# The first mixture's outputs: gated in place, split into a rounded and a rest part, and brought to the tokens in rounded passes

## The diff under test

The first layer's mixture takes a form like the second's, for tokens and context alike:

- `spread` on VectorE now writes selection tiles of ones, rounded (`SMX_r`, `SMC_r`), and sums each row's gate into a column of `GC`: two instructions for each of the twelve tiles, where there was one.
- `gated` on VectorE multiplies a whole tile of outputs by its column of `GC`, in place. Ten of twelve tiles are gated behind experts 12, 13 and 15; the two that hold the last expert (`YSX` tile 7, `YSC` tile 3) come after it.
- For each feature column m, `rest_high` on ScalarE writes the column of all twelve tiles, rounded, to one of three buffers (`RHX`, `RHC`), and `rest_low` on VectorE writes into the tiles what is left. Column 0 goes in two parts: first without the two last tiles, then those.
- TensorE makes two rounded matmuls for each tile and feature column, one with the rest and one with the rounded part: 16 of 512 columns and 8 of 256 for each m.
- ScalarE and VectorE put the squares and the residual of column m among the rounding of column m + 3.

```diff
-        GC = small[:, 160:168]
+        GC = small[:, 160:172]
+        YSC_r = S(14336, 4, D, of=scr_r)
+        RHX = [S(off, 8, P, of=scr_r) for off in (19200, 20224, 21696)]
+        RHC = [S(off, 4, P, of=scr_r) for off in (5120, 5632, 18432)]
...
+        def gated(dve, j):
+            pre, n, ys, last = ("x", j, YSX, 2 * j + 1) if j < 8 else ("c", j - 8, YSC, 4 * (j - 8) + 3)
+            for step in (f"free.d{pre}0.{last}", f"free.pb0.{j if j < 8 else 'c' + str(j - 8)}"):
+                if later(dve, step):
+                    dve.wait_ge(*at(step))
+            did(V, dve.tensor_scalar(ys[:, n, :], ys[:, n, :], GC[:, j:j + 1], None, ALU.mult).then_inc(vector_done, 1), f"yg.{j}")
+
+        def parts_of(m):
+            return ((0, 7, 0, 3), (7, 8, 3, 4)) if m == 0 else ((0, 8, 0, 4),)
+
+        def rest_high(act, m):
+            o = slice(m * P, m * P + P)
+            for n, (x0, x1, c0, c1) in enumerate(parts_of(m)):
+                for step in [f"yg.{x1 - 1}", f"yg.{7 + c1}", "free.pb0.c3"] + ([f"mo0.{m - 3}.{TX}"] if m >= 3 else []):
+                    if later(act, step):
+                        act.wait_ge(*at(step))
+                did(A_, act.activation(RHX[m % 3][:, x0:x1, :], YSX[:, x0:x1, o], ACT.Copy).then_inc(scalar_done, 1))
+                did(A_, act.activation(RHC[m % 3][:, c0:c1, :], YSC[:, c0:c1, o], ACT.Copy).then_inc(scalar_done, 1), f"rh.{m}.{n}")
+
+        def rest_low(dve, m, n):
+            x0, x1, c0, c1 = parts_of(m)[n]
+            o = slice(m * P, m * P + P)
+            if later(dve, f"rh.{m}.{n}"):
+                dve.wait_ge(*at(f"rh.{m}.{n}"))
+            did(V, dve.tensor_tensor(YSX_r[:, x0:x1, o], YSX[:, x0:x1, o], RHX[m % 3][:, x0:x1, :].bitcast(F32), ALU.subtract).then_inc(vector_done, 1))
+            did(V, dve.tensor_tensor(YSC_r[:, c0:c1, o], YSC[:, c0:c1, o], RHC[m % 3][:, c0:c1, :].bitcast(F32), ALU.subtract).then_inc(vector_done, 1), f"rl.{m}.{n}")
...
+                for j in {12: (0, 1, 2), 13: (3, 4, 5), 15: (6, 8, 9, 10)}.get(e, ()) if i == 0 else ():
+                    gated(dve, j)
...
-            if later(pe, f"ys{i}"):
-                pe.wait_ge(*at(f"ys{i}"))
             for m in range(KT):
-                for s0, sn in segs:
-                    b = bank(pe, f"mo{i}.{m}.{s0}")
-                    ys, sm, nj, pre = (YSX, SMX, 8, "") if s0 == 0 else (YSC, SMC, 4, "c")
-                    for j in range(nj):
...
-                        ins = pe.matmul(b[:, 0:sn], ys[:, j, m * P:m * P + P], sm[:, j, :], start=j == 0, stop=j == nj - 1)
-                    did(T_, ins.then_inc(tensor_done, 1), f"mo{i}.{m}.{s0}")
+                bx, bc = bank(pe, f"mo0.{m}.0"), bank(pe, f"mo0.{m}.{TX}")
+                o = slice(m * P, m * P + P)
+                for n, (x0, x1, c0, c1) in enumerate(parts_of(m)):
+                    if later(pe, f"rl.{m}.{n}"):
+                        pe.wait_ge(*at(f"rl.{m}.{n}"))
+                    for j in range(x0, x1):
+                        pe.matmul(bx, YSX_r[:, j, o], SMX_r[:, j, :], start=j == 0, stop=False)
+                        ins = pe.matmul(bx, RHX[m % 3][:, j, :], SMX_r[:, j, :], start=False, stop=j == 7)
...
+                    for c in range(c0, c1):
+                        pe.matmul(bc[:, 0:TC], YSC_r[:, c, o], SMC_r[:, c, :], start=c == 0, stop=False)
+                        ins = pe.matmul(bc[:, 0:TC], RHC[m % 3][:, c, :], SMC_r[:, c, :], start=False, stop=c == 3)
+                did(T_, ins.then_inc(tensor_done, 1), f"mo0.{m}.{TX}")
...
+            for m in range(3):
+                rest_high(act, m)
+            for m in range(KT):
+                if m + 3 < KT:
+                    rest_high(act, m + 3)
+                residual_scalar(act, "mo0", SEGS, NEXT["moe0"], (m,))
...
-                    if i == 1:
-                        ab = AB[:, n % 2, 0:sn]
-                        did(V, dve.scalar_tensor_tensor(ab, t[:, 0:sn], col("iop", 0), ab, ALU.is_equal, ALU.mult,
-                                                        accum_out=GC[:, j:j + 1]).then_inc(vector_done, 1))
-                        did(V, dve.tensor_scalar(SMX_r[:, j, :], t[:, 0:sn], col("iop", 0), None, ALU.is_equal).then_inc(vector_done, 1), f"free.pb{i}.{j}")
-                        continue
-                    did(V, dve.scalar_tensor_tensor(sm[:, j, :], t[:, 0:sn], col("iop", 0 if pre == "" else 1),
-                                                    AB[:, n % 2, 0:sn], ALU.is_equal, ALU.mult).then_inc(vector_done, 1), f"free.pb{i}.{pre}{j}")
+                    ab = AB[:, n % 2, 0:sn]
+                    did(V, dve.scalar_tensor_tensor(ab, t[:, 0:sn], col("iop", row), ab, ALU.is_equal, ALU.mult,
+                                                    accum_out=GC[:, n:n + 1]).then_inc(vector_done, 1))
+                    did(V, dve.tensor_scalar(sm[:, j, :], t[:, 0:sn], col("iop", row), None, ALU.is_equal).then_inc(vector_done, 1), f"free.pb{i}.{pre}{j}")
...
+            rest_low(dve, 0, 0)
+            gated(dve, 7)
+            gated(dve, 11)
+            rest_low(dve, 0, 1)
+            rest_low(dve, 1, 0)
+            rest_low(dve, 2, 0)
+            for m in range(KT):
+                residual_vector(dve, "mo0", segs, (0, 1), NEXT["moe0"], (m,))
+                if m + 3 < KT:
+                    rest_low(dve, m + 3, 0)
```

More of the change, by code:

```diff
@@ L848, in build @@
         SMX_r = S(0, 8, TX, of=scr_r)
-        SMC = S(4096, 4, TC)
+        SMC_r = S(4096, 4, TC, of=scr_r)
         AB = S(5120, 2, 512)
@@ L1071, in experts_vector @@
                     spread(e - 12)
-                if i == 1:
-                    for j in {12: (0, 1), 13: (2, 3), 15: (4, 5, 6, 7)}.get(e, ()):
-                        gated_low(dve, j)
+                for j in {12: (0, 1), 13: (2, 3), 15: (4, 5, 6, 7)}.get(e, ()) if i == 1 else ():
+                    gated_low(dve, j)
+                for j in {12: (0, 1, 2), 13: (3, 4, 5), 15: (6, 8, 9, 10)}.get(e, ()) if i == 0 else ():
+                    gated(dve, j)
         def spread_items(i, part):
@@ L1148, in moe_tensor @@
                 return
-            if later(pe, f"ys{i}"):
-                pe.wait_ge(*at(f"ys{i}"))
             for m in range(KT):
-                for s0, sn in segs:
-                    b = bank(pe, f"mo{i}.{m}.{s0}")
-                    ys, sm, nj, pre = (YSX, SMX, 8, "") if s0 == 0 else (YSC, SMC, 4, "c")
-                    for j in range(nj):
-                        if later(pe, f"free.pb{i}.{pre}{j}"):
-                            pe.wait_ge(*at(f"free.pb{i}.{pre}{j}"))
-                        ins = pe.matmul(b[:, 0:sn], ys[:, j, m * P:m * P + P], sm[:, j, :], start=j == 0, stop=j == nj - 1)
-                    did(T_, ins.then_inc(tensor_done, 1), f"mo{i}.{m}.{s0}")
+                bx, bc = bank(pe, f"mo0.{m}.0"), bank(pe, f"mo0.{m}.{TX}")
[6 more added lines that the diff above has]
+                        ins = pe.matmul(bx, RHX[m % 3][:, j, :], SMX_r[:, j, :], start=False, stop=j == 7)
+                    if x1 == 8:
+                        did(T_, ins.then_inc(tensor_done, 1), f"mo0.{m}.0")
+                    for c in range(c0, c1):
+                        pe.matmul(bc[:, 0:TC], YSC_r[:, c, o], SMC_r[:, c, :], start=c == 0, stop=False)
+                        ins = pe.matmul(bc[:, 0:TC], RHC[m % 3][:, c, :], SMC_r[:, c, :], start=False, stop=c == 3)
+                did(T_, ins.then_inc(tensor_done, 1), f"mo0.{m}.{TX}")
         def moe_scalar(act, i):
@@ L1195, in moe_scalar @@
             experts_scalar(act, i, spread)
-            residual_scalar(act, f"mo{i}", moe_segs(i), NEXT[f"moe{i}"])
+            if i == 1:
+                residual_scalar(act, "mo1", XSEG, NEXT["moe1"])
+                return
+            for m in range(3):
[4 more added lines that the diff above has]
+                residual_scalar(act, "mo0", SEGS, NEXT["moe0"], (m,))
         def moe_vector(dve, i):
@@ L1272, in spread @@
                 for n, pre, j in spread_items(i, part):
-                    sn, sm = (TX, SMX) if pre == "" else (TC, SMC)
+                    sn, sm, row = (TX, SMX_r, 0) if pre == "" else (TC, SMC_r, 1)
                     t = tile(dve, f"pb{i}.{pre}{j}")
@@ L1276, in spread @@
                         dve.wait_ge(*at(f"free.ab{i}.{pre}{j}"))
-                    if i == 1:
-                        ab = AB[:, n % 2, 0:sn]
-                        did(V, dve.scalar_tensor_tensor(ab, t[:, 0:sn], col("iop", 0), ab, ALU.is_equal, ALU.mult,
-                                                        accum_out=GC[:, j:j + 1]).then_inc(vector_done, 1))
-                        did(V, dve.tensor_scalar(SMX_r[:, j, :], t[:, 0:sn], col("iop", 0), None, ALU.is_equal).then_inc(vector_done, 1), f"free.pb{i}.{j}")
-                        continue
-                    did(V, dve.scalar_tensor_tensor(sm[:, j, :], t[:, 0:sn], col("iop", 0 if pre == "" else 1),
```

(13 more changed lines are left out.)

## What the kernel has to compute

```python
def ec_moe(h, router, wg, wu, wd):
    cap = CAPACITY_FACTOR * t // N_EXPERTS
    aff = jax.nn.softmax((h @ router).astype(jnp.float32), axis=-1)
    gates, idx = lax.top_k(jnp.swapaxes(aff, 1, 2), cap)
    xs = jax.vmap(lambda hb, ib: hb[ib])(h, idx)
    hid = jax.nn.silu(jnp.einsum('becd,edf->becf', xs, wg)) * jnp.einsum('becd,edf->becf', xs, wu)
    ys = jnp.einsum('becf,efd->becd', hid, wd) * gates[..., None].astype(h.dtype)
    return jax.vmap(lambda ib, yb: jnp.zeros((t, d), h.dtype).at[ib.reshape(-1)].add(yb.reshape(-1, d)))(idx, ys)

x = x + g2x * ec_moe(hx, ...)
ctx = ctx + g2c * ec_moe(hc, ...)
```

## Where the time went without the edit

| what | value |
|---|---|
| median of 3 runs | 3802.98 us (3800.29 to 3806.8) |
| profiled execution, span from first to last instruction | 3806.2 us |
| TensorE busy | 3538.5 us, 93% of the span |
| VectorE, ScalarE busy | 1367.1 us (36%), 1025.2 us (27%) |
| share of TensorE in the chain that ended last | 77% |
| HBM read | 630.92 MB, 174 GB/s over the span |

### One profiled run, no edit

How to read it: one execution, slowest core, us unless ns; L and a number is a source line. 1 busy time by engine, 2 the same in 40 slices (tenths; PEclk the granted TensorE clock), 3 DMA queues, 4 the chain that set the end, 5 groups by cost and what they waited for, 6 DMA issues and landing times.

```text
span 3806.2 us, 63151 instructions
## 1 busy us (share of the span) xinstructions
PE 3538.5 (93%) x28236; PEld 2192.0 (58%) x28236; DVE 1367.1 (36%) x2462; ACT 1025.2 (27%) x1992; POOL 283.6 (7%) x242
## 2 busy tenths in 40 slices
PE   6989999999899999999778887899999999999998
PEld 4555344334457588888443332356568885647886
DVE  2242001001532267777440000255453435545343
ACT  3130111111342255545210001224232322423131
POOL 0010000000000234443100000000000000000000
PEclk9999999999799999999989999999999999999999
DMA  8246988984334344332429999831133222122320
GB/s 345 78 183 272 370 320 332 362 341 172 130 116 171 89 97 93 74 72 72 158 116 377 421 415 421 354 101 45 45 100 100 89 76 86 45 67 89 97 92 23
DMA packets 340511, 666.47 MB, mean 175 GB/s; under 512 B 156600, under 2 KB 250296, under 8 KB 284944
## 3 DMA queue, kind: packets, MB, share of 16 engines
q1 hardware_dynamic: 330128, 633.14, 46.0%
q10 hardware_dynamic: 6912, 18.88, 1.3%
q0 software_dynamic: 3200, 10.42, 0.8%
HBM read 630.92 MB, written 31.46 MB: 174 GB/s over the span
## 4 chain that ended last, share of the span: by engine, by line
PE 77%; DVE 8%; DMA 7%; ACT 3%; POOL 2%; issue 1%; SPq 0%; DVEq 0%; ACTq 0%; POOLq 0%
PE ps L952 13%; PE ps L957 5%; DMA ring<-in_moe_wu 4%; PE ps L627 4%; PE ps L2970 3%; PE ps L2954 3%; PE ps L2971 3%; PE ps L2953 3%; PE ps L2952 3%; PE ps L2969 3%; PE ps L2569 3%; PE ps L2675 3%; POOL ring L1732 2%; PE ps L2293 2%; PE ps L1360 2%; PE ps L1385 2%
## 5 line engine op out<-in xcount | busy, mean ns | idle before, releaser
L952 PE MATMUL ps<-ring,H 128*64 128x512 f32 x2016 | 483.0, 601 | 36.9 <-DMA ring<-in_moe_wu 32.4
L1061 DVE TENSOR_TENSOR scr<-ps,scr 128x512 f32<-128x512 f32 x32 | 22.1, 692 | 921.7 <-PE ps L957 516.4
L952 PEld LDWEIGHTS ps<-ring,H 128*64 128x64 f32 x2016 | 143.4, 137 | 321.5 <-issue 246.4
L952 PE MATMUL ps<-ring,scr 128*64 128x512 f32 x1016 | 246.3, 603 | 31.6 <-DMA ring<-in_moe_wd 27.9
L2934 DVE TENSOR_TENSOR ring_rounded<-ring,scr_rounded 128x2048 fp32r<-128x2048 f32 x64 | 146.7, 2293 | 218.7 <-ACT scr_rounded L2927 218.3
L2952 PE MATMUL ps<-scr_rounded,ring_rounded 128*128 128x512 f32 x512 | 203.6, 398 | 0.0
L2954 PE MATMUL ps<-scr_rounded 128*128 128x512 f32 x512 | 202.6, 396 | 0.0
L2971 PE MATMUL ps<-scr_rounded 128*128 128x512 f32 x512 | 202.4, 395 | 0.0
L2953 PE MATMUL ps<-H_rounded,scr_rounded 128*128 128x512 f32 x512 | 202.3, 395 | 0.0
L2969 PE MATMUL ps<-scr_rounded,ring_rounded 128*128 128x512 f32 x512 | 201.7, 394 | 0.0
L2927 ACT ACTIVATE scr_rounded<-ring 128x2048 fp32r<-128x2048 f32 x64 | 122.1, 1908 | 244.7 <-PE ps L2971 244.7
(11 more groups left out here) (479 smaller groups left out, 6239.4 us busy)
## 6 DMA issues: line engine op xcount, KB each, us to landing
ring<-in_moe_wu SPq DMA_DIRECT2D x128, 1024.0 KB, 8.5
ring<-in_moe_wd SPq DMA_DIRECT2D x127, 1024.0 KB, 9.2
ring<-in_moe_wg SPq DMA_DIRECT2D x124, 1024.0 KB, 8.3
ring<-in_mlp_w SPq DMA_DIRECT2D x64, 1024.0 KB, 5.4
ring<-in_ada_w SPq DMA_DIRECT2D x48, 1024.0 KB, 11.6
ring<-in_w_in SPq DMA_DIRECT2D x14, 1024.0 KB, 5.2
ring<-in_w_out SPq DMA_DIRECT2D x8, 1024.0 KB, 5.2
st_kka<-scr ACTq DMA_DIRECT2D x16, 384.0 KB, 3.5
```

The lines of the kernel that those rows point to most:

```text
L952: ins = pe.matmul(bx[64 * n:64 * n + 64, :], stat_x(k), w[:, k % 4, :], start=k == 0, stop=k == KT - 1)
```

## Measured

Faster: a run takes 0.67% less time than it did.

The changed kernel takes 3777.81 us (median of 4 runs, 3772.89 to 3779.69) against 3801.64 (4 runs): a ratio of 0.9933, 95% interval 0.9919 to 0.9947, or 20 to 31 us faster. The forecast was 3776, range 3767 to 3789.

A forecast was written before the change was run, and what follows sets the result against it. TensorE's column rate was taken to bound the stage. From the last copies, column 0 ends at 9.7 us, seven columns add 33.7, the last experts 0.5: 43.9 against 70.75, gain 27, so 3802.98 becomes 3776 us, range 3767 to 3789.

The forecast's parts named there:

- The columns: TensorE in the rewritten stage: 16 matmuls at 0.238 us and 8 at 0.126, 4.81 us per feature column, eight 38.5 us.
- The relay: Stage start: ScalarE rounds, VectorE subtracts; TensorE starts 3.1 us after the last copies, column 1 is ready at 8.8.
- The clock: Stage start: after 6.0 us without work, 3.5 us at half clock in column 0, which ends at 9.7 us.
- a sign of being wrong: Rewritten stage: granted clock under 1 beyond the first 7 us would show the forecast wrong.
- The last experts: Layer 0's last four experts: the second selection instruction moves TensorE by 0.5 us; bounds nothing and 2 us.
- Nothing given back: Behind the stage: transfers and tail take back none of the gain; 1.7 us allowed either way for the clock.
- Sum: Stage end after the last copies: 43.4 + 0.5 = 43.9 us against 70.75 before, a gain of 27 us.
- The clock at half through the stage: Rival: TensorE keeps 1.2 GHz through all eight columns, 77 us; 10 us slower, 3813; chance 0.02.
- The relay as the pace: Rival: rounding, rest and product run one after another, 8.4 us a column; 2 us faster at most, 3801; chance 0.04.
- No change: Outcome claimed if each column's rounding, rest and product ran in sequence: stage end at 69 us against 70.75; chance 0.04.
- The prediction's 5 us from a free buffer to a ready rest: Later columns: 1.7 + 1.9 us and VectorE's 1.2 us of adding, some 5 us; needed 9.6 us later.

The follow-up runs named there:

- busy experiment: Changed kernel plus six plain 128x512 matmuls, results unread, filling TensorE's wait for the first rest; 3778.99 us (one run), 40.75 us from last copies to first conditioning block.
- the changed kernel's second profile: Profile from measuring the changed kernel again, unedited, beside another variant on the same chip; 3775.3 us (5 runs), 0.9925 of the kernel before.
- plain experiment: Changed kernel with its gating kept but sums by plain float32 matmuls as before, no rounding or rests; 3805.01 us (12 runs), 1.0007 of the kernel before.

## Afterwards

### Why the prediction was right

- *The columns* (4.81 forecast) took 4.62. The term was 4% too dear: 0.229 and 0.119 us a matmul here against 0.238 in the second layer and 0.126 in the gather. Over seven columns that is 1.3 us.
- *The relay* (start at 3.1, column 1's rest at 8.8 after the copies) came at 3.1 and, by the busy experiment and the kernel after, at 8.2 to 8.3. Interpolated prices held: 0.95 and 1.09 us in the rows above against 0.95 and 1.08.
- *The clock* was at half for 4.3 us after work resumed, not 3.5; column 0 ended 9.8 us after the copies (913.42) against 9.7, because the longer stretch and the cheaper matmuls cancel. (The rows that the 3.5 came from give a rise 3.6 us after the dense matmuls, not the 3.8 that the prediction read: 0.69 over 1004 to 1006 puts it at 1005.2.) That column 0 came out within 0.1 us is thus luck. Counted from the copies the low clock ended at 7.4 us, just past the 7 us that the prediction had named as a sign of being wrong. The busy experiment shows idling as the cause here. It also agrees with the Trainium skill, "TensorE: Matmul & The Clock Gate", section "What's actually happening", by which the half rate is the resting state and activity releases it: with work in the gap, 1.00.
- *The last experts* lost 0.34 us at the last part and 0.22 at the third (by the timeline from 3.15 to 3.37 us between the spreading matmuls and the next product); 0.5 was forecast. A swing of 3.3 us, by the clock falling or not behind the first two parts, is not the change's: from the first to the third part's spreading matmuls it is 75.8 us in the kernel before and 75.9 in the changed kernel's second profile, with a fall behind each of the first two parts, and 72.5 in its first, with none.
- *Nothing given back*: the 29.3 us to the next dense products are the same.
- *Sum*: 28.6 us in the stage less 0.6 ahead of it, 28, where 27 were forecast. The whole shows 23.8 between medians (20 to 31), and 28.8 (24 to 33) when repeated. That the whole came within 2 us of the forecast 3776 is better than the runs can tell, which spread over 7 us; the stage is the better test.
- *Rivals.* The clock at half through the stage did not come: 1.00 from 911 on. The relay as the pace did not come either, but I priced it wrongly. "No change" counted the waits and left out what they do to the clock; with one buffer the stage ends 78.8 us after the copies against 70.7 before, 8 us later, and the whole is 13 us slower by its one run, so that rival ended on the other side. The prediction's 5 us from a free buffer to a ready rest were too long: two buffers lose nothing, and 3.6 us was the better sum.

The range's upper end was wide for what was known, and the forecast missed the cheap gain beside it: it had ten of the twelve tiles gated while VectorE waits for TensorE's last expert products, and did not ask what could be moved there.

### What to carry to other kernels

When a stage that TensorE bounds gets another form of matmul, the start distances of the same form elsewhere in the trace price it, here to 4%. A relay of ScalarE and VectorE ahead of the first matmul makes TensorE idle, and idle time can cost twice: here 6.0 us without work (3.1 of them the relay's), and 2.1 us by the half clock behind it, where the kernel before had lost 1.7 after 2.9 us. Put the relay's first items where the engines now wait for TensorE, and order TensorE's work so that what needs the last results comes last: 8 us here, more than a quarter of what the change itself gave. When buffers are cut, price a recurring wait with the slow clock that may follow it, not by its length alone: 36.6 us here where the waits are 25.

### What the runs showed of the hardware

- With one buffer, six of seven waits of 3.5 to 3.7 us before a column were followed by a stretch of half clock in it: columns of 4.6 us of work took 6.4 to 6.5 (some 10 less the wait). Behind one wait of 3.6 us the clock stayed up.
- Around 6 us without work the clock was low for 6.8 us (904.2 to 911.0), 4.3 of them under dense matmuls; after 2.2 us in the plain experiment not at all, after 2.9 us in the kernel before for 3.4 us. The last two are one execution each, so whether the length of the gap decides is not shown.
- The clock also fell where TensorE's records leave no gap. In the kernel before, with TensorE busy in the whole of 770 to 780 us, it was 1.00 until 776 and 0.50 in 777 to 779, behind the spreading matmuls (from 773.01), whose operands have 16 rows where the expert products' have 128. In the changed kernel's first profile the same matmuls (from 777.73) were followed by 1.00.
- Rounded matmuls with alternating weight loads start 0.229 us apart at 512 columns and 0.119 at 256, though one weight load takes 0.19 us.
